# Emitting the next attention unit's projections inside the current unit's attention loop

## The diff under test

The body of the unit loop is cut into `proj_items`, a list of 13 closures (9 for q and k, 4 for v), `attention` and `make_norm`. The first unit is projected ahead; each later unit's 13 items are emitted one by one after the steps of the unit before, from the two general banks alone. The normalisation of a head pair is emitted after the second step of the next unit, and has scratch tiles of its own. Weights are loaded two units ahead. The multiplication with the cosine follows the projection directly, ahead of the swap matmul. The diagonals of the convolution are built between the GLU tiles of the channels, the fourth after them.

```diff
+                add("dve", lambda h: h.tensor_copy(ckb, convk), reads=[smallb], writes=[ckbb])
+                def build_diag(c):
+                    add("dve", lambda h, c=c: h.tensor_tensor(
+                        diag[:, c, :, :], identh.unsqueeze(1).broadcast_to([128, 31, 128]),
+                        ckb[:, c, :].unsqueeze(2).broadcast_to([128, 31, 128]), ALU.mult),
+                        reads=[cstb, ckbb], writes=[Buf("dg")] + dgclaim)
+                    diagb.w.append(sc.q["dve"][-1])
                 for c in range(4 if doA else 0):
+                    if c > 0:
+                        build_diag(c - 1)
                     for n in range(NT):
...
-                add("dve", lambda h: h.tensor_copy(ckb, convk), reads=[smallb], writes=[ckbb])
-                for c in range(4):
...
+                if doA:
+                    build_diag(3)
...
+                rcp = [ar2.get([TT], F32) for _ in range(2)]
+                rcpb = [Buf("rcp%d" % i) for i in range(2)]
...
+                def proj_items(ui, pool):
+                    p, g, wi, d, nb, tok = unit_ctx(ui)
                     tiles = [(j, n) for j in range(2) for n in range(NT)]
+                    state = {}
                     def proj_stage(j, n):
                         tsl = slice(n * TT, (n + 1) * TT)
-                        b = self.next_bank("proj")
+                        b = self.next_bank(pool)
                         for k in range(KC):
...
+                        ti = self.rot("t12", 2)
                         add("dve", lambda h, b=b, ti=ti, tsl=tsl: h.tensor_tensor(t1[ti], ps[:, b, :], rope[:, 0, tsl], ALU.mult),
                             reads=[pbuf[b], ropeb], writes=[t1b[ti]])
+                        return b, zi, ti
...
+                    def qk_item(i):
+                        def fn():
+                            if i < len(tiles):
+                                cur = tiles[i] + proj_stage(*tiles[i])
+                            if i > 0:
+                                swap_stage(*state["prev"])
+                            if i < len(tiles):
+                                state["prev"] = cur
+                        return fn
+                    def v_item(T4):
...
+                    return [qk_item(i) for i in range(len(tiles) + 1)] + [v_item(T4) for T4 in range(4)]
+
+                def make_norm(p):
...
+                            b = self.next_bank("gen")
...
+                            add("dve", lambda h, b=b, ti=ti: h.reciprocal(rcp[ti], ps[:, b, :]),
...
                     prev = None
-                    for T in range(nT):
+                    for T in range(16):
                         cur = qk_stage(T)
...
                         if prev is not None:
                             pv_stage(T - 1, *prev)
                         prev = cur
...
+                        if T == 1 and pending is not None:
+                            pending()
+                        if extra:
+                            extra.pop(0)()
+                    pv_stage(15, *prev)
+                    while extra:
+                        extra.pop(0)()
+
+                if units:
+                    load_unit_w(0)
+                    if len(units) > 1:
+                        load_unit_w(1)
+                    for it in proj_items(0, "proj"):
+                        it()
+                    pending = None
+                    for ui, (p, g) in enumerate(units):
+                        if ui + 2 < len(units):
+                            load_unit_w(ui + 2)
+                        extra = proj_items(ui + 1, "gen") if ui + 1 < len(units) else []
+                        attention(ui, extra, pending)
+                        pending = make_norm(p) if g == 2 else None
+                    if pending is not None:
+                        pending()
```

More of the change, by code:

```diff
@@ L700, in load_unit_w, with unit_ctx, tok @@
                             writes=[wqb[wi][j]], dma="wq%d_%d" % (wi, j))
-                load_unit_w(0)
                 if 'b' not in cfg.get('l0p', 'ab'):
                     units = units[:cfg.get('nunits', 0)]
-                pending = [None]
-                for ui, (p, g) in enumerate(units):
+                def unit_ctx(ui):
+                    p, g = units[ui]
                     wi = ui % 2
[L708 to L711, removed]
+                    d, nb = DIL[g], NBLK[g]
+                    def tok(T, cnt=128):
+                        r, jj = T // nb, T % nb
+                        st0 = r + d * 128 * jj
+                        return slice(st0, st0 + d * (cnt - 1) + 1, d)
+                    return p, g, wi, d, nb, tok
+                def proj_items(ui, pool):
+                    p, g, wi, d, nb, tok = unit_ctx(ui)
                     tiles = [(j, n) for j in range(2) for n in range(NT)]
+                    state = {}
                     def proj_stage(j, n):
                         tsl = slice(n * TT, (n + 1) * TT)
-                        b = self.next_bank("proj")
+                        b = self.next_bank(pool)
                         for k in range(KC):
-                            add("pe", lambda h, b=b, k=k, j=j, wi=wi, tsl=tsl: h.matmul(
+                            add("pe", lambda h, b=b, k=k, j=j, tsl=tsl: h.matmul(
                                 ps[:, b, :], wq[wi][:, k, j, :], hn[:, k, tsl], start=(k == 0), stop=(k == KC - 1)),
@@ L721, in proj_stage @@
                         add("act", lambda h, b=b, zi=zi: h.copy(zb[zi], ps[:, b, :]), reads=[pbuf[b]], writes=[zbb[zi]])
[L722 to L728, removed]
                         ti = self.rot("t12", 2)
@@ L731, in swap_stage @@
                             reads=[pbuf[b], ropeb], writes=[t1b[ti]])
+                        return b, zi, ti
+                    def swap_stage(j, n, b, zi, ti):
+                        tsl = slice(n * TT, (n + 1) * TT)
+                        dstT, dstb = (qT[wi], qTb[wi]) if j == 0 else (kT[wi], kTb[wi])
+                        b2 = self.next_bank(pool)
+                        add("pe", lambda h, b2=b2, zi=zi: h.matmul(ps[:, b2, :], pswap, zb[zi], start=True, stop=True),
+                            reads=[zbb[zi], cstb], writes=[pbuf[b2]])
                         add("dve", lambda h, b2=b2, ti=ti, tsl=tsl: h.tensor_tensor(t2[ti], ps[:, b2, :], rope[:, 1, tsl], ALU.mult),
@@ L735, in swap_stage @@
                             reads=[t1b[ti], t2b[ti]], writes=[dstb[n]])
[L736 to L759, removed]
@@ L760, in l0_mixer @@
-                    if pending[0] is not None:
-                        pending[0]()
-                        pending[0] = None
+                    def qk_item(i):
[7 more added lines that the diff above has]
+                        return fn
@@ new lines, in v_item, with fn @@
+                    def v_item(T4):
+                        def fn():
+                            b = self.next_bank(pool)
+                            for tt_ in range(4):
+                                T = T4 * 4 + tt_
+                                tk = tok(T)
+                                for k in range(KC):
+                                    add("pe", lambda h, b=b, k=k, tk=tk, tt_=tt_: h.matmul(
+                                        ps[:, b, tt_ * 128:(tt_ + 1) * 128], hn[:, k, tk], wq[wi][:, k, 2, :],
+                                        start=(k == 0), stop=(k == KC - 1)),
+                                        reads=[wqb[wi][2]] + [hnb[k][n] for n in range(NT)], writes=[pbuf[b]])
+                            dstv = vx[wi][:, T4 * 4:T4 * 4 + 4, :].rearrange("p t (x c) -> p t x c", c=64)[:, :, 0:3:2, :]
+                            srcv = ps[:, b, :].rearrange("p (t x c) -> p t x c", t=4, x=2)
+                            add("act", lambda h, dstv=dstv, srcv=srcv: h.copy(dstv, srcv), reads=[pbuf[b]], writes=[vxb[wi][T4]])
+                        return fn
@@ new lines, in proj_items, with fn @@
+                    return [qk_item(i) for i in range(len(tiles) + 1)] + [v_item(T4) for T4 in range(4)]
+                def make_norm(p):
+                    def fn():
+                        for n in range(NT):
+                            tsl = slice(n * TT, (n + 1) * TT)
+                            b = self.next_bank("gen")
+                            add("pe", lambda h, b=b, tsl=tsl: h.matmul(
+                                ps[:, b, :], sel32[:], den[0:2, tsl], start=True, stop=True),
+                                reads=[denb, sel32b], writes=[pbuf[b]])
+                            ti = self.rot("rcp", 2)
+                            add("dve", lambda h, b=b, ti=ti: h.reciprocal(rcp[ti], ps[:, b, :]),
+                                reads=[pbuf[b]], writes=[rcpb[ti]])
+                            add("dve", lambda h, ti=ti, tsl=tsl, p=p: h.tensor_tensor(
+                                mixcat[:, 4 + p, tsl], acc_o[:, tsl], rcp[ti], ALU.mult),
+                                reads=[rcpb[ti], acc_ob], writes=[mcb[4 + p][n]])
```

(17 more changed lines are left out.)

## What the kernel has to compute

```python
def even_mixer(h, w_in, conv_k, conv_b, ln_g, ln_b, w_out, cos, sin):
    z = h @ w_in                                   # 1024 -> 5632
    a_lin, a_gate, qkv = jnp.split(z, [512, 1024], axis=-1)
    a = a_lin * jax.nn.sigmoid(a_gate)
    a = causal_depthwise_conv(a, conv_k) + conv_b  # width 31, 512 channels
    a = jax.nn.silu(layer_norm(a, ln_g, ln_b))
    q, k, v = jnp.split(qkv, 3, axis=-1)           # 24 heads of 64
    q, k = apply_rope(q, cos, sin), apply_rope(k, cos, sin)
    for g, (window, dilation) in enumerate(((128, 1), (512, 4), (2048, 16))):
        o, lse = dilated_group_attention(q_g, k_g, v_g, window, dilation)  # 8 heads
    att = sum over g of softmax_g(lse) * o_g
    return jnp.concatenate([a, att], axis=-1) @ w_out
```

## Where the time went without the edit

| | before |
|---|---|
| times of two runs | 2608.44 and 2803.24 us |
| the profiled execution: its own time, span of its slowest core | 2611.42 us, 2609.6 us |
| spans of the eight cores | 2592.2 to 2609.6 us |
| mean granted TensorE clock of the cores | 0.829 to 0.849 |
| busy over the span: TensorE, VectorE, ScalarE, GpSimd | 83%, 34%, 22%, 23% |
| chain that ended last: TensorE, VectorE, DMA | 76%, 10%, 5% |
| attention units, first projection to last step | 323.3 to about 1078 us |
| TensorE idle ahead of the PV matmuls, until VectorE's mask (L807) | 19.5 us |
| TensorE idle ahead of the first score matmuls, until a normalisation's reciprocal (L859) | 29.9 us |

### Its profile

One profiled execution on the slowest core, in us unless ns is written; L12 is line 12 of the kernel. 1 busy time (PEld: TensorE's weight loads), 2 busy tenths in 40 slices (PEclk: granted clock), 3 DMA queues, 4 the chain that ended last, 5 costly groups with the idle time before them and its releaser, 6 DMA issues.

```text
span 2609.6 us, 30861 instructions; the slowest of 8 cores (2592.2 to 2609.6 us)
## 1 busy us (share of the span) xinstructions
PE 2173.9 (83%) x10705; PEld 1017.9 (39%) x10705; DVE 892.6 (34%) x1287; ACT 571.7 (22%) x1140; POOL 596.5 (23%) x567
## 2 busy tenths in 40 slices
PE   5679698878878878577999999888557899999966
PEld 3234244434534534243444444333223344444422
DVE  2732223434444443426131120542234420302244
ACT  2213332222222222111202112111221212021122
POOL 1202212302302211003513325200112424142301
PEclk6789867867767767578999999989778999999966
DMA  5400121111201200231222322211103122322111
GB/s 142 81 1 1 11 26 13 13 13 13 20 6 13 25 1 1 55 107 26 33 40 33 48 34 33 33 16 19 30 0 49 19 47 33 46 36 33 17 65 65
DMA packets 90233, 84.60 MB, mean 32 GB/s; under 512 B 39138, under 2 KB 83556, under 8 KB 89956
## 3 DMA queue, kind: packets, MB, share of 16 engines
q0 software_dynamic: 82448, 54.93, 15.6%
q1 hardware_dynamic: 7636, 27.70, 3.2%
HBM read 129.15 MB, written 8.39 MB: 53 GB/s over the span
## 4 chain that ended last, share of the span: by engine, by line
PE 76%; DVE 10%; DMA 5%; issue 4%; ACT 3%; POOL 2%; DVEq 0%; SPq 0%; POOLq 0%; ACTq 0%
PE ps L491 21%; PE ps L513 17%; PE ps L717 7%; PE ps L824 4%; PE ps L829 4%; PE ps L627 4%; PE ps L753 3%; PE ps L924 3%; DMA arena<-x 3%; DVE hn L470 2%; PE ps L602 2%; PE ps L797 2%; DVE arena L859 2%; DMA wr<-w_in 2%; PE ps L954 1%
## 5 line engine op out<-in xcount | busy, mean ns | idle before, releaser
L491 PE MATMUL ps<-mixcat,wr 128*128 128x512 bf16 x2560 | 576.8, 389 | 0.0
L495 DVE TENSOR_TENSOR arena<-ps,arena 128x512 f32<-128x512 f32 x320 | 218.7, 690 | 739.3 <-PE ps L491 739.3
L513 PE MATMUL ps<-hn,wr 128*128 128x512 bf16 x2048 | 451.3, 382 | 6.0 <-DVE hn L470 5.7
L491 PEld LDWEIGHTS ps<-mixcat,wr 128*128 128x128 bf16 x2560 | 255.9, 100 | 315.6 <-issue 27.7
L520 POOL TENSOR_TENSOR mixcat<-rl 128x512 bf16<-128x512 bf16 x256 | 267.0, 1043 | 187.8 <-ACT rl L518 187.6
L513 PEld LDWEIGHTS ps<-hn,wr 128*128 128x128 bf16 x2048 | 201.4, 98 | 254.4 <-issue 17.7
L518 ACT ACTIVATE rl<-ps 128x512 bf16<-128x512 f32 x256 | 152.9, 597 | 634.5 <-PE ps L513 633.1
L734 POOL TENSOR_TENSOR arena<-arena 128x512 bf16<-128x512 f32 x96 | 121.7, 1273 | 532.9 <-DVE arena L732 484.1
L717 PE MATMUL ps<-hn,arena 128*128 128x512 bf16 x768 | 204.3, 418 | 23.7 <-DMA arena<-w_in 23.7
L829 PE MATMUL ps<-arena,cst 128*2 128x128 bf16 x600 | 157.0, 262 | 49.2 <-DVE arena L783 38.4
L824 PE MATMUL ps<-arena 128*128 128x128 bf16 x600 | 169.5, 283 | 19.6 <-DVE arena L807 19.5
(11 more groups left out here) (105 smaller groups left out, 1843.9 us busy)
## 6 DMA issues: line engine op xcount, KB each, us to landing
wr<-ffn_w POOLq DMA_DIRECT2D x32, 1024.0 KB, 9.0
arena<-x SPq DMA_DIRECT2D x32, 512.0 KB, 4.1
arena<-w_in POOLq DMA_DIRECT2D x36, 256.0 KB, 5.1
out<-arena SPq DMA_DIRECT2D x16, 512.0 KB, 2.6
wr<-w_in POOLq DMA_DIRECT2D x7, 1024.0 KB, 10.9
wr<-w_out POOLq DMA_DIRECT2D x4, 1024.0 KB, 18.4
arena<-rope_d SPq DMA_DIRECT2D x1, 2048.0 KB, 13.7
cst<-cst_d POOLq DMA_DIRECT2D x1, 257.0 KB, 5.8
```

The lines of the kernel that those rows point to most:

```text
L491: add("pe", lambda h, b=b, s_=s_, fc=fc, mc=mc, tsl=tsl: h.matmul(ps[:, b, :], self.wring[s_][:, fc, mc * 128:(mc + 1) * 128], src[:, fc, ...
L495: add("dve", lambda h, b=b, m=m, tsl=tsl: h.tensor_tensor(hT[:, m, tsl], ps[:, b, :], hT[:, m, tsl], ALU.add), reads=[pbuf[b], hTb[m][n]], ...
L513: add("pe", lambda h, b=b, s_=s_, k=k, mc=mc, tsl=tsl: h.matmul(ps[:, b, :], self.wring[s_][:, k, mc * 128:(mc + 1) * 128], hn[:, k, tsl], ...
```

## Timing with the edit

The edit saved 2.3% of the run time.

| | before | after |
|---|---|---|
| median of the runs | 2609.16 us | 2548.92 us |
| ratio, with its 95% interval | | 0.9767 [0.9756, 0.9779] |
| the profiled execution: its own time, span of its slowest core | 2611.42, 2609.6 us | 2550.35, 2548.8 us |
| mean granted TensorE clock of that core | 0.830 | 0.875 |
| first projection of the attention stage | 323.3 us | 310.6 us |

The two times of before that are shown further up lie 7% apart: in some executions the cores of one die, or of both, show a lower mean granted clock and take some per cent longer, and the ratio, unlike the medians, leaves such runs out on both sides.

The account below looks back on a forecast made before the run. The prediction took the stage as bound by TensorE, partly by its clock. Its terms came near 145 us, with some 15 us more lost or won in queues: 2460 us against about 2610, range 2390 to 2560.

Parts of the forecast that it names:

- The attention matmuls speed up because dense projections hold the clock: Attention loop: interleaved projections keep the clock high; about 50 us from PV and denominator matmuls, an estimated 15 from scores.
- The slow first microseconds of each projection phase go: Start of each unit's projections: the slow first microseconds were claimed to give about 20 us.
- Waits for masks and evacuations: Attention loop: an independent item now stands between, so 45 us of waits for masks and VectorE's denominator evacuations go.
- a remark on queues: Beside the summed terms: some 15 us more lost or won in queues.
- The normalisation stays a stall: Normalisation: four reciprocals still ahead of the masks in VectorE's queue, its matmuls sharing two banks with projections; no gain.
- Early diagonals: Ahead of the convolution: building diagonals between GLU tiles removes about 14 of 18.9 us; one build of four stays.
- the first weight load stays exposed: First weight load: the wait for it stays, with no gain counted.
- The way to a slower kernel: Attention stage: mixture holds the low clock, 11 units' projections about 20 us slower each; about 2750 us, one chance in ten.
- one discount on the attention matmuls: Attention loop: 66 us for PV and denominator matmuls cut to about 50 for 11 units and an imperfect clock.

## Review

### Why the prediction was right in kind and wrong in size

The forecast was 2460 us, 150 us of gain; 60 us came. The main cause of the outcome is TensorE's clock, which won in one place and lost in another. Interleaving projections of 512 columns with the short attention matmuls raised the granted clock (a full-step unit from 0.70 to 0.90), and PV, denominator and score matmuls took 52.3 us less. But the clock still fell in steps that had no projection beside them, and the other matmuls of the stage took 41.4 us more, 26.8 of them the v projections, so all matmuls together won only 10.9 us. The rest of the gain is 31.6 us of shorter waits of TensorE, 12.7 us ahead of the attention and 4.7 us at its end. Without interleaving, with all 13 items ahead of the 16 steps and the cosine product behind the swap, the kernel took 2588.9 us, so interleaving brought 40 us and the rest of the change 20. That the uneven items are the main cause of what is missing is shown by a kernel that dealt the same matmuls out evenly over the 16 steps: it took 2507.6 us in place of 2548.9, three quarters of it by the pace of the matmuls.

Point by point, with the forecast's terms:

- *The attention matmuls speed up because dense projections hold the clock; 50 us for PV and denominators, 15 for scores.* Right in kind, and somewhat smaller: 42.6 and 9.7 us, counted from start to start. The 50 us came from 0.055 us for each of 1,200 matmuls; the starts on which the forecast rested, 0.15 and 0.22 us apart, differ by 0.07, so 0.055 is an assumption, and 0.036 us is what came.
- *The slow first microseconds of each projection phase go, 20 us.* This step failed: nothing went, 190.5 to 190.8 us of q/k projections. There are 13 items for 16 steps, so each unit ends in three steps of attention alone; the clock falls there (0.50 at the end of the first unit), and the next unit's first item takes 3.59 us in place of 1.90. Before the change the first item of all 12 units paid this; after it still nine of the 11 interleaved ones do, and some second items too.
- *Left out of the sum: the clock loss spreads to work that had been at the high clock.* The ninth item is a lone swap matmul (0.39 us on the timeline). The first v item behind it was slow in all 11 units, 3.10 us in place of 1.98 in the first, and v projections went from 90.4 to 117.2 us: 27 us back. 15.6 us of these are that first item and 6 us the last v item within the attention of the four units of dilation 1, where ScalarE does the evacuations: in the first of them it follows a wait of 1.30 us for one, at a clock of 0.50. Filling the swap step and the last three steps with 352 useless matmuls, 83 us of work, cost only 26 us in all, left no first v item slow and brought v projections to 99.8 us, which shows the cause. Normalisation matmuls, now amid attention steps and no longer behind a dense phase, gave back another 7 us. The swaps gave back 7 us too, but not by the clock: behind 88 of them the next matmul is now a score matmul, which at the high clock starts 0.31 us after the swap, where the next projection matmul started 0.21 us after it; what delays the score matmul is open.
- *Waits for masks and evacuations, 45 us.* Mis-sized: the masks' fell by 14 us, VectorE's evacuation's by 19, which is 33 of the 45; ScalarE's evacuation's rose by 3, and some 14 us of short waits of swaps and scores for ScalarE went, which the forecast did not count. And the items brought a wait of their own that the forecast had only as a remark on queues: 17 us for VectorE's cosine product, which must read its bank before the next projection or swap can have it, because only two banks are left to the projections. With all items ahead of the attention steps, the early place of the cosine product alone cost 44 us (2632.8 us with it, 2588.9 with the product behind the swap).
- *The normalisation stays a stall.* Right: 32.0 us of TensorE's idle time before, 27.8 after. With copies in place of its reciprocals, which leaves the division out, the kernel took 2510.4 us, 38 us less.
- *Early diagonals, 14 us; the first weight load stays exposed.* Right: the wait ahead of the convolution fell by 13.0 us, the attention begins 12.7 us earlier, and its first projection waits 23.8 us for weights as before.
- *The way to a slower kernel: the mixture holds the low clock, 2750 us (its own terms, 11 times 20 us more and 70 us less, make 2760).* It did not happen; from the second to the last q/k item of the second unit the granted clock was 1.00.

The sum: 12.7 us ahead of the attention, 52.3 us of faster attention matmuls and 31.6 us of shorter waits, less 41.4 us given back by v, swap, normalisation and q/k matmuls, and 4.7 us at the stage's end make 59.9 us, with 60.2 us measured. Against the forecast's terms, 144 us, 41 us are missing by what v, swap and normalisation matmuls gave back, 20 by the first items of the projection phases, 13 by the attention matmuls, 9 by the waits (the stage's end counted with them) and 1 by the diagonals. The forecast had the direction and the mechanism for the attention matmuls. Its error was to allow for the clock with one discount on the attention matmuls rather than to ask, step by step, what is dense and what isn't, and what then happens to the dense work itself.

### What to carry to other kernels

When dense matmuls are interleaved with sparse ones, count the items against the steps: a step without a dense item, or a lone short one, can cost its own time and the next dense item's too, so split the items until every step has one. Price the interleaved side as well as the other; work that ran at the high clock in one block can lose there what the sparse work wins. And an operation that has to move ahead because fewer banks are left is a change of its own, worth a run by itself.

### What the runs showed of the hardware

The granted clock fell to 1.2 GHz, and stayed there, without a long idle stretch of TensorE. In the attention loop before the change it was 0.52 over 37.2 us with 30.33 us of matmuls and no idle stretch over 1.65 us; in the last steps of the changed kernel's first unit it fell amid PV and denominator matmuls with a single idle time, of 0.25 us, in the seven microseconds before. The Trainium skill's page "TensorE: Matmul & The Clock Gate", in its section "Why this matters for your kernels", names idle gaps between bursts of matmuls as what brings the low clock back. This trace differs: short matmuls, PV ones of 128 columns alternating with denominator ones of two output rows, went along with the low clock without a long gap. What of them the chip counts as activity, no run here shows.

The low clock costs dense matmuls more than these. Alternating PV and denominator matmuls of 128 columns start 0.15 us apart at the high clock and 0.21 at the low one, a factor of 1.4 and not two. A v item of 32 matmuls, with as many columns (0.057 us apart in a dense phase), took 1.98 us at the high clock and 3.58 at the low, a q/k item 1.90 and 3.59, a factor of 1.8 to 1.9. And a reciprocal of 128x512 from PSUM takes VectorE 3.35 us, five times a copy of the same tile at 0.69 us.
